# The pooling layer of a two-layer decoder step, rebuilt: state sums ahead of the norm, the norm per four tiles, no window additions on GpSimd, pooling weights in their own buffer

**Trace summary.** The page is one execution under the profiler, slowest core; times in us unless marked ns, Lnnn a source line. Parts: engine busy times, 40 slices in busy tenths (PEclk is TensorE's granted clock), DMA queues, the critical chain, the costliest instruction groups (busy, mean ns, idle before and its releaser), DMA issues.

```text
span 2789.8 us, 68006 instructions
## 1 busy us (share of the span) xinstructions
PE 2634.1 (94%) x25416; PEld 2537.0 (91%) x25416; DVE 1644.8 (59%) x2737; ACT 1302.3 (47%) x1995; POOL 499.0 (18%) x806
## 2 busy tenths in 40 slices
PE   3899999999999879999899999889999999999997
PEld 2899999999999879999777777779999999999997
DVE  7766546664466487533465656435766456654664
ACT  1566434443344355433455555534666344433442
POOL 4222102220022300000012221222222012200222
PEclk7999999999999989999999999989999999999999
DMA  3554444444444544444101010044554545454544
GB/s 115 168 163 160 159 158 153 160 154 158 157 159 138 181 135 148 157 158 164 47 26 38 26 38 26 23 164 160 166 165 159 172 159 164 158 170 161 165 145 141
DMA packets 113711, 378.13 MB, mean 136 GB/s; under 512 B 12080, under 2 KB 22960, under 8 KB 113328
## 3 DMA queue, kind: packets, MB, share of 16 engines
q1 hardware_dynamic: 113584, 376.26, 40.8%
HBM read 363.61 MB, written 12.60 MB: 135 GB/s over the span
## 4 chain that ended last, share of the span: by engine, by line
PE 90%; DVE 5%; ACT 2%; issue 1%; POOL 0%; DVEq 0%; DMA 0%; ACTq 0%; POOLq 0%
PE bank L552 26%; PE bank L554 25%; PE bank L553 25%; PE bank L661 11%; DVE pext L1396 1%; PE bank L632 1%; DVE inv L1345 1%; DVE h_lo L1197 0%; PE bank L788 0%; PE bank L797 0%; PE bank L616 0%; PE bank L849 0%; DVE gram L1344 0%; DVE gram L1343 0%; ACT kp L1013 0%
## 5 line engine op out<-in xcount | busy, mean ns | idle before, releaser
L1147 DVE TENSOR_TENSOR wlo<-raw,whi 128x1024 fp32r<-128x1024 f32 (+1 forms) x672 | 801.9, 1198 | 666.9 <-ACT whi L872 646.5
L552 PE MATMUL bank<-h_hi,whi 128*128 128x290 f32 (+1 forms) x3520 | 1060.4, 301 | 41.3 <-DVE h_lo L1173 26.3
L872 ACT ACTIVATE whi<-raw 128x1024 fp32r<-128x1024 f32 (+1 forms) x672 | 689.8, 1033 | 830.5 <-PE bank L554 821.6
L554 PE MATMUL bank<-h_hi,wlo 128*128 128x290 f32 (+1 forms) x3520 | 1057.6, 300 | 0.0
L553 PE MATMUL bank<-h_lo,whi 128*128 128x290 f32 (+1 forms) x3520 | 1056.6, 300 | 0.0
L552 PEld LDWEIGHTS bank<-h_hi,whi 128*128 128x128 f32 x3520 | 668.5, 190 | 44.5 <-issue 30.5
L553 PEld LDWEIGHTS bank<-h_lo,whi 128*128 128x128 f32 x3520 | 669.0, 190 | 0.1
L554 PEld LDWEIGHTS bank<-h_hi,wlo 128*128 128x128 f32 x3520 | 668.9, 190 | 0.0
L552 PE MATMUL bank<-act_hi,whi 128*128 128x304 f32 (+1 forms) x1376 | 410.2, 298 | 0.9 <-DVE act_lo L1256 0.9
L554 PE MATMUL bank<-act_hi,wlo 128*128 128x304 f32 (+1 forms) x1376 | 410.5, 298 | 0.0
L553 PE MATMUL bank<-act_lo,whi 128*128 128x304 f32 (+1 forms) x1376 | 409.8, 298 | 0.0
(11 more groups left out here) (210 smaller groups left out, 3024.5 us busy)
## 6 DMA issues: line engine op xcount, KB each, us to landing
raw<-W_all SPq DMA_DIRECT2D x648, 512.0 KB, 3.3
raw<-W_all SPq DMA_DIRECT2D x32, 192.0 KB, 3.2
wkv_out<-sout SPq DMA_DIRECT2D x16, 288.0 KB, 2.2
l<-L_all SPq DMA_DIRECT2D x16, 256.0 KB, 2.8
s<-wkv_st SPq DMA_DIRECT2D x16, 256.0 KB, 2.9
x<-xT SPq DMA_DIRECT2D x4, 608.0 KB, 5.9
x_spill<-x SPq DMA_DIRECT2D x1, 2432.0 KB, 7.2
x<-x_spill SPq DMA_DIRECT2D x1, 2432.0 KB, 9.7
```

What stands on the lines that cost most here:

```text
L552: mm_(acc, wh, xh, start=first, stop=False)
L554: return mm_(acc, wl, xh, start=False, stop=last)
L872: activation(WHI[q][:, 0:n], RAW[q][:, 0:n], ACT.Copy).then_inc(whi_ready, 1)
L1147: tt(WLO[q][:, 0:n], RAW[q][:, 0:n], WHI[q][:, 0:n].bitcast(f32), ALU.subtract).then_inc(wlo_ready, 1)
```

**Timings so far.**

| what | value |
|---|---|
| timed runs, median of 3 | 2791.84 us (2791.37 to 2792.53) |
| span of the profiled execution | 2789.8 us |
| PE busy | 2634.1 us (94%) |
| DVE busy | 1644.8 us (59%) |
| ACT busy | 1302.3 us (47%) |
| POOL busy | 499.0 us (18%) |
| chain that ended last | PE 90%, DVE 5%, ACT 2% |
| 0 to 10 us: PE busy, DVE busy, PE clock | 10.00, 0.17, 1.00 |
| 20 to 50 us: PE busy, DVE busy, PE clock | 0.00, 29.96, 0.50 |
| 60 to 90 us: PE busy, DVE busy, PE clock | 30.00, 23.00, 0.97 to 1.00 |

**Computes.**

```python
h = rmsnorm(x, norm_mix)                      # x: rows x 2048
ext = concatenate([prefix, h], axis=1)        # prefix: the last 15 normed rows (zeros for the prompt)
csum = concatenate([zeros, cumsum(ext, axis=1)], axis=1)
for g, w in enumerate((2, 4, 8, 16)):         # four groups of 512 channels
    sl = slice(g * 512, (g + 1) * 512)
    cnt = minimum(w, pos + 1)
    window = csum[:, 16:, sl] - csum[:, 16 - w:16 - w + T, sl]
    diffs.append(window / cnt - ext[:, 15:, sl])
y = einsum('btgc,gcd->btgd', stack(diffs), w_pool)
x = x + y * scale                             # and ext[:, -15:] is the new state
```

**Change tried.** Parameters are loaded first, then `x`, the pooling state, the constants, and the pooling weights into a buffer of their own (`PW`); the table of reciprocal counts shrinks to the first 16 rows (`wcnt`). ScalarE multiplies `x` by the norm's weights (`xg`) between the squares. VectorE sums the state rows of the running sequences before the norm's scale is known (`state_windows`). After the norm it works group by group: one multiplication of four tiles, prompt windows, one fused scaling and subtraction. GpSimd copies the new rows into `pext` for the output. The first MLP weights are loaded without waiting, and split on ScalarE ahead of the pooled squares.

```diff
+            sp.dma_start(PAR, params).then_inc(par_loaded, 16)
             for i in range(4):
                 sp.dma_start(x[:, 4 * i:4 * i + 4, :], xT[:, 4 * i:4 * i + 4, :]).then_inc(x_loaded[i], 16)
-            sp.dma_start(PAR, params).then_inc(in_loaded, 16)
-            sp.dma_start(CON, consts[:, 0:NRES]).then_inc(in_loaded, 16)
-            sp.dma_start(rcnt, consts[:, NRES:].rearrange("p (g t) -> p g t", g=4)).then_inc(pst_loaded, 16)
-            sp.dma_start(pext[:, :, POOL_STATE + PROMPT:], pool_st).then_inc(pst_loaded, 16)
-            load_group(0, "pool", None)
-            load_group(1, "pool", unit_used)
+            sp.dma_start(pext[:, :, PS0:], pool_st).then_inc(pst_loaded, 16)
+            sp.dma_start(CON, consts).then_inc(in_loaded, 16)
+            for g in range(2):
+                sp.dma_start(PW[:, 4 * g:4 * g + 4, :], W_all[4 * g:4 * g + 4].rearrange("q p n -> p q n")).then_inc(pw_loaded[g], 16)
...
+    def prompt_windows(tt, grp, link):
         src, n = pext[:, 4 * grp:4 * grp + 4, :], 0
         for s in range(grp + 1):
             d = 1 << s
+            dst = win[s % 2]
             n += d
+            link(tt(dst[:, :, n:PS0], src[:, :, n:PS0], src[:, :, n - d:PS0 - d], ALU.add))
             src = dst
         return src
+    def state_windows(tt, grp, link):
+        src, n = pext[:, 4 * grp:4 * grp + 4, :], 0
+        for s in range(grp):
+            d = 1 << s
+            dst = win[s % 2]
+            n += d
+            link(tt(dst[:, :, PS0 + n:PEXT], src[:, :, PS0 + n:PEXT], src[:, :, PS0 + n - d:PEXT - d], ALU.add))
+            src = dst
+        d, rows = 1 << grp, by_sample(src[:, :, PS0:PEXT])
+        link(tt(by_sample(sums[:, 4 * grp:4 * grp + 4, :]), rows[..., POOL_STATE:], rows[..., POOL_STATE - d:POOL_STATE + TSAMPLE - d],
+                ALU.add))
...
# ScalarE
+            act.wait_ge(ones_set, 1)
+            activation(meansq[:, 0:1], ones[:, 0:1], ACT.Sqrt)
             for k in range(KT):
                 act.wait_ge(x_loaded[k // 4], 16)
                 if k >= 4:
                     act.wait_ge(sq_used, k - 3)
                 square(k)
+                if k >= 4:
+                    scaled_x(k - 4)
+            scaled_x(KT - 4)
             norm_root(0)
+            for k in range(KT - 3, KT):
+                scaled_x(k)
+            for q in range(4):
+                split(G["in00"], "in00", q)
             act.wait_ge(sq_used, KT)
-            for k in range(8):
-                square_pooled(k)
             for q in range(4):
-                square_pooled(8 + 2 * q)
-                square_pooled(9 + 2 * q)
+                for k in range(4 * q, 4 * q + 4):
+                    square_pooled(k)
                 residual_rows(0, 4 * q, 4 * q + 4)
-                split(G["in00"], "in00", q)
...
# VectorE
+            vec.wait_ge(pst_loaded, 16)
+            for grp in range(4):
+                state_windows(tt, grp, link)
             norm_scale(0)
...
-            for grp in (3, 2, 0, 1):
-                for k in range(4 * grp, 4 * grp + 4):
-                    stt(pext[:, k, POOL_STATE:POOL_STATE + PROMPT], prompt(x[:, k, :]), par("mix0", k), prompt(rnorm), ALU.mult, ALU.mult)
-                    ins = stt(ext_samples(pext[:, k, :], POOL_STATE)[:, :, POOL_STATE:], samples(x[:, k, :]),
-                              par("mix0", k), samples(rnorm), ALU.mult, ALU.mult)
-                ins.then_inc(pooled_norm, 1)
+            def sample_sums():
+                vec.wait_ge(xg_ready, KT)
+                tt(news, xg[:, :, PROMPT:TOK], rnorm[:, PROMPT:TOK].rearrange("p (o t) -> p o t", o=1).broadcast_to([128, KT, TOK - PROMPT]),
+                   ALU.mult).then_inc(news_ready, 1)
+                vec.wait_ge(news_ready, 1)
+                for t in range(TSAMPLE):
+                    now = row_sums[:, 4:, :, t:]
+                    link(tt(now, now, new_rows[:, 4:, :, t:t + 1].broadcast_to([128, KT - 4, NSEQ, TSAMPLE - t]), ALU.add))
+                link(tt(row_sums[:, 0:4], row_sums[:, 0:4], new_rows[:, 0:4], ALU.add))
+                link(tt(row_sums[:, 0:4, :, 1:], row_sums[:, 0:4, :, 1:], new_rows[:, 0:4, :, 0:TSAMPLE - 1], ALU.add))
             for grp in range(4):
+                ks = slice(4 * grp, 4 * grp + 4)
+                hh, pdiff = pext[:, ks, :], pdiff_all[:, ks, :]
+                vec.wait_ge(xg_ready, 4 * grp + 4)
+                link(tt(hh[:, :, POOL_STATE:PS0], xg[:, ks, 0:PROMPT],
+                        rnorm[:, 0:PROMPT].rearrange("p (o t) -> p o t", o=1).broadcast_to([128, 4, PROMPT]), ALU.mult))
+                src = prompt_windows(tt, grp, link)
+                head = src[:, :, POOL_STATE:POOL_STATE + 16]
+                link(tt(head, head, con("wcnt")[:, 16 * grp:16 * grp + 16].rearrange("p (o t) -> p o t", o=1).broadcast_to([128, 4, 16]),
+                        ALU.mult))
+                stt(pdiff[:, :, 0:PROMPT], src[:, :, POOL_STATE:PS0], 1.0 / WINDOWS[grp], hh[:, :, POOL_STATE:PS0], ALU.mult, ALU.subtract)
+                if grp == 0:
+                    sample_sums()
+                stt(pdiff[:, :, PROMPT:TOK], sums[:, ks, :], 1.0 / WINDOWS[grp], news[:, ks, :], ALU.mult, ALU.subtract)\
+                    .then_inc(pdiff_ready, 1)
+                if grp >= 2:
+                    pooled_x(0, 2 * grp - 4)
+                    pooled_x(0, 2 * grp - 3)
+            for q in range(3):
                 split(G["in00"], "in00", q)
+            residual_rests(0, 0, 4)
+            pooled_x(1, 0)
+            pooled_x(1, 1)
+            residual_rests(0, 4, 8)
+            pooled_x(1, 2)
+            pooled_x(1, 3)
+            split(G["in00"], "in00", 3)
+            residual_rests(0, 8, KT)
...
# GpSimd
-            for grp in (3, 2):
-                pool.wait_ge(pooled_norm, 4 - grp)
-                windows(nc.gpsimd.tensor_tensor, grp, (win[2], win[4]) if grp == 3 else (win[3], win[2]), pool_link)
-                pool.sem_inc(win_ready, 1)
+            pool.wait_ge(news_ready, 1)
+            nc.gpsimd.tensor_copy(by_sample(pext[:, :, PS0:PEXT])[..., POOL_STATE:], by_sample(news)).then_inc(news_kept, 1)
```

More of the change, by code:

```diff
@@ L97 @@
 CCOL, _at = {}, 0
-for _n, _w in [("eye", C), ("gram", 2 * C), ("gram_tail", 2 * C), ("lev", 6 * C), ("seq", 9), ("rcnt", 4 * TOK)]:
+for _n, _w in [("eye", C), ("gram", 2 * C), ("gram_tail", 2 * C), ("lev", 6 * C), ("seq", 9), ("wcnt", 4 * 16)]:
     CCOL[_n] = (_at, _w)
@@ L101 @@
 NCON = _at
-NRES = CCOL["rcnt"][0]
 def constants():
@@ L130, in constants @@
     put("seq", (seq[row][:, None] == np.arange(9)[None, :]) & ~dead[row][:, None])
-    tok = np.arange(TOK)
-    cnt = np.stack([np.where(tok < PROMPT, np.minimum(w, tok + 1), w) for w in WINDOWS])
-    put("rcnt", np.tile((np.float32(1) / cnt.astype(np.float32)).reshape(1, -1), (128, 1)))
+    first = np.stack([np.float32(w) * (np.float32(1) / np.minimum(w, np.arange(16) + 1).astype(np.float32)) for w in WINDOWS])
+    put("wcnt", np.tile(first.reshape(1, -1), (128, 1)))
     return out
@@ L190, in build @@
     at_hl = list(top)
+    xg = sb("xg", [128, KT, TOK], at=list(top))
     HLO = sb("h_lo", [128, KT, TOK], f32r)
@@ L196, in build @@
     PAR = sb("par", [128, NPAR])
-    CON = sb("con", [128, NRES])
+    CON = sb("con", [128, NCON])
     w0_half, a0_half, ka_half, ka_rest, kk_neg = [
@@ L210, in build @@
     pext = sb("pext", [128, KT, PEXT], at=at)
-    win = [sb(f"win{i}", [128, 4, PEXT], at=at) for i in range(5)]
-    rcnt = sb("rcnt", [128, 4, TOK], at=at)
+    win = [sb(f"win{i}", [128, 4, PEXT], at=at) for i in range(2)]
+    sums, news = [sb(n, [128, KT, NSEQ * TSAMPLE], at=at) for n in ("sums", "news")]
+    PW = sb("pool_weights", [128, 8, 8 * 128], at=at)
     at = list(top)
@@ L289, in build @@
      mix_ready, hhi_ready, h_ready, h0_ready, pdiff_ready, pool_evac,
-     pool_clear, u_ready, c0_ready, silu_ready, gated, acthi_ready, act_ready, ulast_saved,
+     pool_clear, par_loaded, xg_ready, news_ready, news_kept, u_ready, c0_ready, silu_ready, gated, acthi_ready, act_ready, ulast_saved,
      hid_ready, spilled, refilled, chunk_clear, out_tile, shlast_ready) = [
@@ L294, in build @@
         mix_ready hhi_ready h_ready h0_ready pdiff_ready pool_evac
-        pool_clear u_ready c0_ready silu_ready gated acthi_ready act_ready ulast_saved
+        pool_clear par_loaded xg_ready news_ready news_kept u_ready c0_ready silu_ready gated acthi_ready act_ready ulast_saved
         hid_ready spilled refilled chunk_clear out_tile shlast_ready""".split()]
@@ L298, in build @@
     x_loaded = [sem(f"x_loaded{i}") for i in range(4)]
-    squared, sq_used, pooled_norm, win_ready = [sem(n) for n in ("squared", "sq_used", "pooled_norm", "win_ready")]
+    squared, sq_used, pw_loaded0 = [sem(n) for n in ("squared", "sq_used", "pw_loaded0")]
+    pw_loaded = [pw_loaded0, sem("pw_loaded1")]
     prefix_set = [sem(f"prefix_set{i}") for i in range(2)]
@@ L358, in shifted @@
```

(73 more changed lines are left out.)

**After the run.** Faster: a run takes 0.89% less time than it did.

The kernel after takes 2766.95 us (median of 4 runs, 2764.59 to 2768.18) against 2792.09 for the kernel before in the same runs: a ratio of 0.9911, 95% interval 0.9898 to 0.9924, or 25.1 us less. Its profiled execution has a span of 2766.4 us; its own time was 2768.18, the slowest of the four.

What follows compares the result with a forecast made beforehand. TensorE was taken to bound the kernel almost everywhere: reciprocal near 23, pooling from 29.5, its 35.3 us ending near 65, plus 4 us lag put the first MLP matmul at 69, 30 us earlier: 2762 us, range 2757 to 2769.

Steps and rivals of the forecast that it cites:

- main cause: Ahead of pooling: sixteen 32-column VectorE scalings cost 24.6 us beside GpSimd's window additions; some 20 us are lost.
- the rest of the kernel merely shifted: Behind the first MLP matmul: nothing changes, so its earlier start, 30 us, should reach the end whole.
- TensorE's 35.3 us of products: Pooling layer: VectorE's later differences come before TensorE needs them, so its 35.3 us of products end near 65.
- 4 us of lag on VectorE: Between pooling's end and the first MLP matmul: VectorE's residuals and weight splits leave about 4 us, half of today's.
- the norm's reciprocal: First layer's norm on VectorE: its reciprocal ends near 23 us instead of 20.4.
- pooling starts: TensorE's pooling matmuls: they start near 29.5 us instead of 56.05, after group 0's 6.5 us on VectorE.
- the last difference at 53: Pooling layer on VectorE: the later groups' differences end at 35, 42 and 53 us, before TensorE needs them.
- the forecast 69: First MLP matmul on TensorE: it starts at 69 us instead of 99.15, 30 us earlier.
- the state load, named as the reason: Ahead of the norm: state sums of about 5.5 us wait for this load, which landed 12.0 us after issue before.
- contrary case: Before pooling: early weight loads and GpSimd's square sums delay it to 56 us, tail grows 9: 2801 us; slower 0.02.
- the samples' part of group 0: Group 0 on VectorE: the samples take about 2.5 us, once, within that group's 6.5 us.

**Why the prediction was right, and where its sum was off.**

**Direction and main cause: right.** The prediction put the gain down to VectorE being held up by GpSimd's window additions before the first MLP matmul, with the rest of the kernel merely shifted. The time fell by 25.1 us, from 2792.09 to 2766.95, inside its range of 2757 to 2769, near its upper end, and 5 us above its point of 2762. The first MLP matmul came 24.8 us earlier (99.15 to 74.32), and what follows it kept its length within 1.5 us.

**The main cause is the removal of GpSimd's additions beside VectorE's work.** Put back into the kernel after as seven additions without any use, they cost 18.9 of the 25.1 us (2785.89 us). From the other side, in the kernel before with the same additions moved to VectorE, sixteen small scalings (32 columns each) fell from 24.6 to 4.0 us, so that pooling began at 34.78 instead of 56.05. That move alone gained only 7.1 us (2785.11 us), because VectorE then has seven additions, 15.7 us, more.

**The leaner VectorE work is the second part.** It makes room for those additions. The kernel before with its additions on VectorE and the kernel after are 18.2 us apart by their medians. With the 18.9 us above this is more than 25.1, so the two parts are not shares of a sum: the first was measured with the leaner work in place, the second with the additions already off GpSimd. Between these two kernels the first MLP matmul moves from 90.60 to 74.32, 16.3 us. By VectorE's timelines the windows fall from 22.2 to 14.7 us (prompt rows alone, the state summed ahead), the differences from 13.2 to 6.7 (one fused instruction for two, and sample rows in one piece), the norm from 9.4 to 5.5, and residuals and weight splits from 26.0 to 20.4, where a wait of 2.4 us for TensorE and three of 1.0 for ScalarE go. Against this stand 3.5 us for the samples' sums and a reciprocal that ends 3.5 us later: 7.4 + 6.5 + 3.8 + 5.6 - 3.5 - 3.5 = 16.3 us. These parts, the early weight loads among them, were read from the traces, not tried one by one.

**The step that failed: which engine sets the end of the pooling layer.** The prediction let VectorE's work lead up to pooling, then took TensorE's 35.3 us of products as the bound (end near 65), and added 4 us of lag on VectorE. Its pieces were close: the norm's reciprocal ends at 23.4 (near 23 was said), pooling starts at 31.6 (29.5) and ends at 67.6 (65). But TensorE's products, on the path for 18.9 us in the kernel before, were not on it after the change. From the reciprocal to the first MLP matmul VectorE was busy 47.7 of 50.9 us. With the norm's multiplications of all four groups put ahead of the first window, pooling started 4.0 us later and the MLP matmul only 0.2 us later. The sum should have been VectorE's total work, with TensorE's products hidden behind it. That the wrong path came so near is in part luck: the prediction had VectorE finish the last difference at 53, and behind that VectorE needed 15.1 us where GpSimd's sums of squares were left out, which makes 68 beside the forecast 69. The reciprocal is in part luck too: the state load, named as the reason, explains 2.1 of its 3 us; squares that end 2.2 us later and a table loaded early, which saves 1.3, make up the rest.

**The term that was too small: VectorE's lag behind the end of pooling, 4 us, which was 6.7.** GpSimd's sums of squares for the second norm, which the change kept, hold VectorE up as the window additions did. The prediction named them only in its contrary case, without a price of their own. Without these sums the first MLP matmul comes at 70.39, 3.5 us behind the end of pooling, so they cost 3.9 of the 5.3 us between the forecast 69 and the measured 74.3. For the other 1.4 us a likely source is the samples' part of group 0, the rows of the running sequences, which took 3.7 us (27.62 to 31.36) where about 2.5 were reckoned; this was not tried.

**The contrary case.** The way to a slower kernel that the prediction named had early loads and square sums hold pooling back to 56 us, with the tail 9 us longer. The state sums behind their load did delay the reciprocal by 2.1 us, and the square sums cost 3.9, but both are small beside the gain.

**What to carry to other kernels.**

When work is put on GpSimd to unload VectorE, ask what VectorE does in that time: an instruction with two inputs from SBUF may wait out a whole GpSimd addition. Here GpSimd's 24 us of additions saved VectorE the 15.7 us that they took once moved there, and cost it 21 us on its own work (small scalings of 24.6 us instead of 4.0). When two engines overlap, add up each engine's total up to the instruction that releases the rest, and take the larger as a first estimate; an early start of the other one may then be slack, as the 4.0 us that pooling could wait show. And after a contention is found in one place, price the same pair of engines wherever it is left.

**What the runs showed of the hardware.**

The wait goes by instruction, not by share. With GpSimd adding 1,756 elements at a time, a VectorE instruction on 64 elements with two SBUF inputs took 3.02 us instead of 0.22; those that read one input from PSUM took 0.53 us on average beside GpSimd's additions of squares, as without them. What an addition stopped was the instruction that VectorE came to behind its start: in the kernel before, each of seven additions stretched one 32-column scaling from 0.25 to over 3 us, while the 272-column scaling that started 0.1 to 0.2 us ahead of each addition kept its 0.5 us.

The Trainium skill, "SBUF — State Buffer", section "Who interferes with whom", says that a VectorE instruction with two SBUF inputs contends with a GpSimd instruction that reads SBUF, one with at most one such input, outside VectorE's 2-port modes, does not, and that the shared port pair is an exclusive lock. The 3.02 us, and the residual adds that kept their 2.57 us for four with and without the sums, agree with it.

The sixteen short additions of squares, 0.83 us each where one stands alone, cost VectorE only 3.9 us, against 18.4 for the seven long ones of 25.6 us in all. Fourteen of the sixteen lie ahead of the first MLP matmul, and eight of these start while VectorE is at its residual adds, which read PSUM and are not held up. How much of a wait falls on VectorE seems to hang on what it happens to run when an addition starts; this was not measured by itself.
